# The S5 gate of a hybrid decoder layer: its products and tanh in pass 1 instead of pass 2

**Trace summary.** How to read it: one execution, slowest core, us unless ns; L and a number is a source line. 1 busy time by engine, 2 the same in 40 slices (tenths; PEclk the granted TensorE clock), 3 DMA queues, 4 the chain that set the end, 5 groups by cost and what they waited for, 6 DMA issues and landing times.

```text
span 1177.4 us, 31682 instructions; the slowest of 8 cores (1161.9 to 1177.4 us)
## 1 busy us (share of the span) xinstructions
PE 1024.4 (87%) x12315; PEld 758.8 (64%) x12388; DVE 536.6 (46%) x1032; ACT 399.5 (34%) x880; POOL 258.3 (22%) x266
## 2 busy tenths in 40 slices
PE   0448879777688689999999997999999999999997
PEld 0325446555454668888888795677777777777773
DVE  3523776757568647674544420233332222322222
ACT  1215377754454324443344351122212212111110
POOL 1724334533434224241222210000000000000000
PEclk9979899887899989999999999999999999999998
DMA  9985378962873945434985599312221221222100
GB/s 174 170 151 117 81 147 156 203 123 54 172 125 82 201 110 157 145 102 125 214 189 154 149 209 219 86 52 92 86 94 66 64 65 64 71 68 73 53 29 36
DMA packets 115922, 139.21 MB, mean 118 GB/s; under 512 B 53032, under 2 KB 74152, under 8 KB 115776
## 3 DMA queue, kind: packets, MB, share of 16 engines
q0 software_dynamic: 26608, 45.62, 24.6%
q1 hardware_dynamic: 84272, 84.88, 24.5%
q10 hardware_dynamic: 4896, 6.69, 1.6%
HBM read 144.23 MB, written 38.54 MB: 155 GB/s over the span
## 4 chain that ended last, share of the span: by engine, by line
PE 65%; DMA 11%; DVE 9%; POOL 6%; issue 5%; another core or an unknown queue 1%; ACT 1%; DVEq 0%; SPq 0%; POOLq 0%; ACTq 0%
PE PS L1061 18%; PE PS L1075 17%; PE PS L954 5%; PE PS L932 5%; PE PS L914 5%; DMA arena<-w_down 4%; POOL arena L2024 3%; PE PS L999 2%; PE PS L980 2%; DMA arena<-ysd 2%; DMA ysd<-arena 2%; DMA arena<-xin 2%; DVE arena L1431 2%; PE PS L641 2%; PE PS L621 2%
## 5 line engine op out<-in xcount | busy, mean ns | idle before, releaser
L1061 PEld LDWEIGHTS PS<-arena 128*128 128x128 bf16 x4352 | 244.3, 98 | 3.5
L1061 PE MATMUL PS<-arena 128*128 128x128 bf16 x4352 | 245.8, 219 | 0.0
L1075 PE MATMUL PS<-arena 128*128 128x512 bf16 x931 | 205.7, 379 | 1.5
L1075 PEld LDWEIGHTS PS<-arena 128*128 128x128 bf16 x960 | 93.3, 98 | 110.0
L1390 ACT ACTIVATE arena<-PS 128x512 bf16<-128x512 f32 x136 | 77.7, 594 | 125.7 <-PE PS L1061 85.7
L1147 ACT ACTIVATE arena<-PS,arena 128x128 bf16<-128x128 bf16 x256 | 92.9, 476 | 69.5 <-PE PS L595 54.5
L2210 POOL TENSOR_TENSOR arena<-arena 128x1 f32<-128x1 f32 x17 | 9.3, 549 | 476.9 <-DVE arena L1962 465.2
L1928 DVE TENSOR_TENSOR arena<-arena 128x512 bf16<-128x512 bf16 x136 | 56.3, 423 | 113.2 <-ACT arena L1390 112.3
L1955 DVE TENSOR_TENSOR arena<-PS,arena 128x1024 f32<-128x1024 f32 x16 | 19.6, 1224 | 187.4 <-PE PS L1075 171.2
L1398 ACT ACTIVATE arena<-arena 128x1024 bf16<-128x1024 f32 x16 | 16.9, 1057 | 252.9 <-DVE arena L1958 252.9
L641 PE MATMUL PS<-arena 128*128 128x512 bf16 x266 | 64.2, 397 | 17.3 <-ACT arena L1258 17.0
(11 more groups left out here) (200 smaller groups left out, 1504.6 us busy)
## 6 DMA issues: line engine op xcount, KB each, us to landing
arena<-xin SPq DMA_DIRECT2D x34, 512.0 KB, 7.7
x1d<-arena SPq DMA_DIRECT2D x17, 512.0 KB, 4.7
arena<-x1d SPq DMA_DIRECT2D x17, 512.0 KB, 4.3
arena<-w_in POOLq DMA_DIRECT2D x4, 2048.0 KB, 29.3
arena<-w_ada POOLq DMA_DIRECT2D x8, 1024.0 KB, 13.8
arena<-w_up POOLq DMA_DIRECT2D x8, 1024.0 KB, 13.4
arena<-w_down POOLq DMA_DIRECT2D x4, 2048.0 KB, 44.3
yout<-arena SPq DMA_DIRECT2D x16, 512.0 KB, 2.9
```

Source lines behind the costliest of these rows:

```text
L1061: ins = e.matmul(bank(2 + i % 4)[:, fi * 128:(fi + 1) * 128], lhsT=wup[k][:, f * 128:(f + 1) * 128], rhs=hT2[T % 2][:, k, :], start=k == 0 ...
L1075: ins = e.matmul(bank(b + hf), lhsT=hid2[T % 2][:, f, :], rhs=wdn(f)[:, hf * 512:(hf + 1) * 512], start=i == 0, stop=i == 31)
```

**Starting point.**

| what | value |
| --- | --- |
| median time of 3 executions | 1178.94 us (1178.92 to 1179.91) |
| span of the profiled execution, slowest core | 1177.4 us |
| spans of the 8 cores in it | 1161.9 to 1177.4 us |
| TensorE busy (matmul) over the span | 1024.4 us, 87% |
| VectorE, ScalarE, GpSimd busy | 536.6, 399.5, 258.3 us |
| first matmul of the q and k projections to the first gate matmul (pass 1) | about 80 to 386.2 us |
| first gate matmul to the last matmul of the output projection (pass 2) | 386.2 to 678.6 us |
| MLP (pass 3) | from there to the end |
| TensorE's waits for the masked scores (VectorE L1633) before the retention's products L705, between 81 and 386 us | 15.7 us in 8 waits, at most 3.2 |
| TensorE's wait for an S5 result on its way through HBM (DMA), before L848, same stretch | 8.8 us, once |
| one tile of pass 2, in the timeline: VectorE starts on the S5 branch's products (L1872) / SyncE issues the next load of x | 610.59 / 617.54 us |
| median from issue to landing of a 256 KB load of hT, issued right after a load of x: between 440 and 550 us / between 550 and 740 us | 5.2 / 10.6 us |

**Computes.**

```python
h = rms_norm(x, norm1_g) * (1 + sc1) + sh1            # sh1, sc1, gt1, sh2, sc2, gt2 from silu(c) @ w_ada + b_ada
z = jnp.einsum('bld,de->ble', h, w_in)                # 1024 -> 4608 columns
q, k, v, g, u, gate_r, gate_s = jnp.split(z, IN_SPLITS, axis=-1)   # 4 x 512, 512, 1024, 1024
...                                                   # rotary on q and k
ret, r_new = retention(q, k, v, r0)                   # chunks of 128, 4 heads
ret = rms_normalize(ret) * jax.nn.silu(g)
ssm, s_re, s_im = s5(u, s0_re, s0_im, ...)            # diagonal complex scan
ssm = jax.nn.gelu(ssm)
ssm = ssm * jax.nn.sigmoid(jnp.einsum('blc,ce->ble', ssm, w_glu))
branch_r = jnp.einsum('blc,cd->bld', ret, w_br)
branch_s = jnp.einsum('blc,cd->bld', ssm, w_bs)
merged = jax.nn.sigmoid(gate_r) * branch_r + jax.nn.sigmoid(gate_s) * branch_s
x = x + gt1 * jnp.einsum('bld,de->ble', merged, w_out)
h2 = rms_norm(x, norm2_g) * (1 + sc2) + sh2
ff = jnp.einsum('blf,fd->bld', jnp.square(jax.nn.relu(jnp.einsum('bld,df->blf', h2, w_up))), w_down)
x = x + gt2 * ff
y = rms_norm(x, norm_f_g)
```

**Patch.** For tiles 3 to 16 (TG = 3) the 64 matmuls of gate_s run in pass 1, from the hT that is in SBUF there: the first half into bank 2, ahead of the previous tile's retention products, the second half into bank 6, at the end of the iteration. ScalarE makes their tanh (ts_1) into a staging tile, which is stored to HBM (tsd, 256 KB a tile) on ScalarE's queue; pass 2 loads it into tsb, a single buffer, once the merge of the tile before has read it. Tiles 0 to 2 keep the gate in pass 2. In pass 2 branch_s then takes banks 2 and 3 and gate_r alone banks 0 and 1. The gate's weights (wGs) are loaded at the start, and those of gate_r (wGr) at T = 12. The eight modulation blocks run at T = 1 to 8 instead of 2 to 7, 10 and 11, in another order, with their bias rows in the output tiles; the decode retention states (R0b) are loaded in two halves at T = 7 and 8 instead of whole at T = 6. The loads of w_down wait for the last gate_r instead of the last gate_s.

```diff
--- before.py
+++ after.py
...
+    tsd = dint("tsd", [NT, 128, D], BF16)
...
+        wGs = AR.alloc([8, 1024], BF16)
         adaB = [AR.alloc([8, 512], BF16) for _ in range(2)]
+        AR.at(R_G + 16 * KB)
         R0b = AR.alloc([16, 4, 128], BF16)
-        AR.at(R_G)
-        wG = AR.alloc([8, 2048], BF16)
+        AR.at(R_G + 16 * KB)
+        wGr = AR.alloc([8, 1024], BF16)
...
-        AR.at(SPEC + 5 * KB)
-        dI = AR.alloc([512], F32)
...
+        dI = Rf.rearrange("p a b -> p (a b)")
...
+        AR.at(R_S5)
...
-        AR.at(R_G + 16 * KB)
-        gts = [AR.alloc([512], F32) for _ in range(2)]
-        gtb = [AR.alloc([512], F32) for _ in range(4)]
+        AR.at(S5W + 26 * KB)
+        gts = [masks[1].rearrange("p a b -> p (a b)"), AR.alloc([512], F32)]
+
+        def ts1_of(T):
+            if T < 12:
+                return ssm.rearrange("p a b -> p (a b)")[:, 0:1024]
+            return ssmg[1].rearrange("p a b -> p (a b)")[:, 0:1024]
...
-        MB_IT = {2: 0, 3: 1, 4: 2, 5: 3, 6: 4, 7: 5, 10: 6, 11: 7}
+        MB_IT = {1 + i: i for i in range(8)}
+
+        TG = 3
+
+        def n_g1(T):
+
+            return 2 * (T - TG)
+
+        def n_g2(T):
+
+            return 2 * (NT - TG + T)
...
                         if j == 0:
                             e.wait_ge(r_vb, T)
+                            if T - 1 >= TG:
+                                e.wait_ge(p_ts, n_g1(T - 1) + 1)
                         else:
...
+                if T - 1 >= TG:
+                    e.wait_ge(p_ts, n_g1(T - 1) + 2)
...
+            def gate_1(T, hh):
+                hT = hT2[T % 2]
+                e.wait_ge(d_wG, 16)
+                if hh == 0:
+                    e.wait_ge(r_vb, T + 1)
+                else:
+                    e.wait_ge(r_uT, T + 1)
+                b = 2 if hh == 0 else 6
+                for mi in range(4):
+                    m = hh * 4 + mi
+                    for k in range(8):
+                        ins = e.matmul(bank(b)[:, mi * 128:(mi + 1) * 128], lhsT=wGs[:, k, m * 128:(m + 1) * 128], rhs=hT[:, k, :], start=k == 0, stop=k == 7)
+                ins.then_inc(p_gs, 1)
...
-                    e.wait_ge(d_R0b, 16)
+                    e.wait_ge(d_R0b, 32)
...
-                if j < 4:
+                if j in (0, 1, 4, 5):
...
-                e.wait_ge(r_vb, PD + 5)
+                e.wait_ge(p_ts, n_g1(PD + 4) + 1)
...
+                if T >= TG:
+                    gate_1(T, 0)
...
-                    e.wait_ge(r_vb, T + 1)
+                    e.wait_ge(p_ts, n_g1(T) + 1)
...
+                if T >= TG:
+                    gate_1(T, 1)
...
                 for hh in range(2):
-                    if T >= 1:
+                    if T >= TG + 1:
+                        e.wait_ge(p_tr, 2 * (T - 1) + 1 + hh)
+                        if s_begun(16 + T) is not None:
+                            e.wait_ge(s_Dc, 2 * s_begun(16 + T) + 1 + hh)
+                    elif T >= 1:
                         e.wait_ge(p_ms, 2 * (T - 1) + 1 + hh)
...
+                            ins = e.matmul(bank(hh)[:, mi * 128:(mi + 1) * 128], lhsT=wGr[:, k, m * 128:(m + 1) * 128], rhs=hT[:, k, :], start=k == 0, stop=k == 7)
...
-                    e.wait_ge(p_tr, 2 * T + 1 + hh)
+                    if T < TG:
+                        e.wait_ge(p_tr, 2 * T + 1 + hh)
+                    elif T == TG:
+                        e.wait_ge(p_ts, n_g2(TG - 1) + 1 + hh)
+                    else:
+                        e.wait_ge(p_ms, 2 * (T - 1) + 1 + hh)
+                    b = hh if T < TG else 2 + hh
                     for mi in range(4):
...
+                            ins = e.matmul(bank(b)[:, mi * 128:(mi + 1) * 128], lhsT=wbs[:, cb[kc], m * 128:(m + 1) * 128], rhs=rhs[kc], start=kc == 0, stop=kc == 3)
...
-                gate_s(T)
+                if T < TG:
+                    gate_s(T)
...
                     for hh in range(2):
-                        e.wait_ge(p_ts, 2 * T + 1 + hh)
-                    state_S5(s_begun(it), 2)
+                        if T < TG:
+                            e.wait_ge(p_ts, n_g2(T) + 1 + hh)
+                        else:
+                            e.wait_ge(p_tr, 2 * T + 1 + hh)
+                    state_S5(s_begun(it), 2 if T < TG else 0)
...
-                        e.wait_ge(p_ts, 2 * NT)
+                        e.wait_ge(p_ms, 2 * NT)
...
+                if T - 2 >= TG:
+                    e.wait_ge(p_gs, n_g1(T - 2) + 2)
...
+                if T == PD:
+                    e.wait_ge(d_gts[1], 32)
...
+            def ts_1(T, hh):
+                e.wait_ge(p_gs, n_g1(T) + hh + 1)
+                if hh == 0:
+                    if T == TG:
+                        e.wait_ge(t_dve, N_CL)
+                        e.wait_ge(t_K, 8)
+                    else:
+                        e.wait_ge(d_tss, 16 * (T - TG))
+                    if T == 12:
+                        e.wait_ge(e_st, 4)
+                c = slice(hh * 512, hh * 512 + 512)
+                e.activation(out=ts1_of(T)[:, c], in_=bank(2 if hh == 0 else 6), func=AF.Tanh, scale=0.5).then_inc(p_ts, 1)
+
+            def store_ts(T):
+                e.wait_ge(p_ts, n_g1(T) + 2)
+                e.dma_start(out=tsd[T], in_=ts1_of(T)).then_inc(d_tss, 16)
...
+                if T >= TG:
+                    ts_1(T, 0)
...
+                if T >= TG:
+                    ts_1(T, 1)
+                    store_ts(T)
...
-                ts_2(T)
+                if T < TG:
+                    ts_2(T)
...
-                if j < 4:
-
-                    e.wait_ge(d_gtb, 64)
-                    if j >= 2:
-                        e.wait_ge(d_gts[j % 2], 16)
-                    e.tensor_tensor(out=gts[j % 2][0:17], in0=bank(7)[0:17, :], in1=gtb[j][0:17], op=ADD).then_inc(m_evB, 1)
+                if j in (0, 1, 4, 5):
+
+                    e.wait_ge(d_gtb, 32 if j < 2 else 64)
+                    e.tensor_tensor(out=gts[j % 2][0:17], in0=bank(7)[0:17, :], in1=gts[j % 2][0:17], op=ADD).then_inc(m_evB, 1)
...
                         e.wait_ge(n_hT, NT + PD + 1)
-                    e.wait_ge(p_ts, 2 * T + 1 + hh)
+                    if T < TG:
+                        e.wait_ge(p_ts, n_g2(T) + 1 + hh)
+                    else:
+                        e.wait_ge(d_tsl, 16 * (T - TG + 2))
                     if T >= 1:
...
-                    b = bank(hh).rearrange("p (a b) -> p a b", a=4)
+                    b = bank(hh if T < TG else 2 + hh).rearrange("p (a b) -> p a b", a=4)
...
+                    if u == 1 and m == 0:
+                        e.wait_ge(d_tss, 16 * (NT - TG))
...
-                c0 = (2048, 2560, 5120, 5632, 3072, 3584, 4096, 4608)[j]
+                c0 = (2048, 2560, 3072, 3584, 5120, 5632, 4096, 4608)[j]
...
             load_adaB(1)
+            cast_load(e, wGs, w_in, d_wG, 3584, 4608)
...
+                    if T == PD:
+                        e.wait_ge(d_gts[1], 32)
...
-                if 2 <= T <= 5:
-                    load_adaB(T)
-                if T in (8, 9):
-                    load_adaB(T - 2)
+                if 1 <= T <= 6:
+                    load_adaB(T + 1)
                 if T == 7:
                     e.wait_ge(d_kd, 32)
                     cast_load(e, wglu, w_glu, d_wglu)
-                if T == 6:
-                    e.wait_ge(d_gts[0], 32)
-                    e.wait_ge(d_gts[1], 32)
-                    e.dma_start(out=R0b.rearrange("p b h e -> p (b h e)"), in_=sret.rearrange("p b c -> p (b c)"), max_dma_last_dim=4096).then_inc(d_R0b, 16)
+                if T in (7, 8):
+                    e.wait_ge(m_mmB, T)
+                    s8 = slice(8 * (T - 7), 8 * (T - 7) + 8)
+                    e.dma_start(out=R0b[:, s8].rearrange("p b h e -> p (b h e)"), in_=sret[:, s8].rearrange("p b c -> p (b c)"), max_dma_last_dim=4096).then_inc(d_R0b, 16)
                 if T == 12:
-                    e.wait_ge(m_mmB, 8)
                     e.wait_ge(r_oT, 1)
-                    e.wait_ge(d_gts[0], 32)
-                    e.wait_ge(d_gts[1], 32)
-                    cast_load(e, wG[:, :, 0:1024], w_in, d_wG, 2560, 3584)
-                if T == 13:
-                    cast_load(e, wG[:, :, 1024:2048], w_in, d_wG, 3584, 4608)
+                    cast_load(e, wGr, w_in, d_wG, 2560, 3584)
...
-            e.wait_ge(p_gs, 2 * NT)
+            e.wait_ge(p_gr, 2 * NT)
...
-            for j, c0 in enumerate((2048, 2560, 5120, 5632)):
-                e.dma_start(out=gtb[j][0:17], in_=b_row[:, c0:c0 + 512].partition_broadcast(17)).then_inc(d_gtb, 16)
+            def load_gtb(j):
+                c0 = (2048, 2560, 5120, 5632)[j]
+                e.dma_start(out=gts[j % 2][0:17], in_=b_row[:, c0:c0 + 512].partition_broadcast(17)).then_inc(d_gtb, 16)
+
+            load_gtb(0)
+            load_gtb(1)
...
-                    e.wait_ge(m_evB, j + 1)
+                    e.wait_ge(m_evB, j + 3)
...
```

(62 more changed lines are left out.)

**Effect.** New time over old: 1.0121, so slower.

The changed kernel takes 1193.78 us (median of 4 executions), the kernel before 1178.93 us beside it. The ratio is 1.0121 with a 95% interval of 1.0099 to 1.0144: 1.2% slower. One of the four executions took 1301.84 us with half of the chip at a lower clock; such slow executions, which the kernel before has too, are left out of all ratios and medians of spans here. In a later comparison the ratio was 1.0097 (1.0060 to 1.0135). The profiled execution of the changed kernel took 1193.25 us, and the span of its slowest core is 1191.7 us; before the span was 1177.4 us.

A forecast was written before the change was run, and what follows sets the result against it. TensorE was taken to bound pass 2, where fourteen tiles lose 50.0 us of gate; pass 2 gives 32 us, pass 1 costs 20, so 12 us faster: 1167 us, between 1148 and 1187.

The forecast's parts named there:

- TensorE bounds pass 2: Pass 2: the chain of waits stays on TensorE's matmuls; the S5 gate is 3.57 of a tile's 15.48 us.
- The load of the stored tanh makes a loop: Pass 2: the single tanh buffer makes a tile's loop about 12.6 us early, 17.6 late, above the old period.
- Shorter DMA queues ease the loop: Late pass 2: the loop eases; some 10 us gained from seven tiles beside w_up, 7 from the last two.
- The first five tiles give 18 us: Early pass 2: 18 us gained from the first five tiles whose gate moves.
- Pass 1 grows by 20 us: Pass 1: the moved gate products lengthen it by 20 us (8 to 35).
- Idle time and the clock: Pass 1: about 60% of the 50 us goes into TensorE's idle time and a clock that rises.
- w_down's loads, started earlier and with less time for their traffic, take 3 us off: End of pass 2: TensorE still waits for w_down; 3 us off the gain for DMA traffic with less time.
- The strongest way to the other side: Late tiles run at the load's 17.6 us loop, giving nothing; pass 1 takes 35 us: 1192 us; slower given 0.20.

**Why the prediction was wrong.**

The forecast was 1167 us, faster by 12 us; measured were 1193.78 us, slower by 15. The main cause is one loop in pass 2: the stored tanh has a single buffer, and its load was issued behind SyncE's wait for VectorE's normalised x. With that load alone issued ahead of the load of x, nothing else changed, the kernel took 1174.47 us (ratio 0.9919 to the kernel before) where the changed kernel beside it took 1196.07 us (1.0097). With a second buffer instead, it took 1177.99 us (0.9937), and with no load at all 1175.31 us (0.9932, its outputs then made from an old tanh). Against the changed kernel's ratio (1.0097 beside the first, 1.0121 in its first runs for the other two) each takes out 21 to 22 us; against 1.0097 the other two take out 19 to 20. With the loop the changed kernel loses about 15 us ahead of pass 2's first output projection and gets 2.6 us back behind it in the median core; without it, it gets 21 to 23 us back.

- *TensorE bounds pass 2, and the gate is 3.57 us of a tile's 15.48.* Right for the kernel before; in the late tiles of the changed kernel it no longer holds, with TensorE idle for 34 of 138 us. At a granted clock of 1.00 the 64 products took 3.57 us before and after, 55.8 ns each. By the Trainium skill, "TensorE: Matmul & The Clock Gate", Part 1, back-to-back matmuls of 128 columns start every 55.6 ns at 2.4 GHz; the trace agrees.
- *The load of the stored tanh makes a loop of about 12.6 us a tile early in pass 2 and 17.6 us late.* Right in size where the loop shows: in the late tiles the changed kernel's loads follow each other every 17.15 and 17.45 us. The late value came from the merge-to-issue time of 7.0 us and the landing of 10.6 us, both read in the kernel before.
- *Shorter DMA queues ease the loop, so the seven tiles beside the loads of w_up still give 10 us, and the last two 7.* This is the step that failed. Nine late tiles were put at 17 us of gain, and the stretch from 555 us to the MLP lost 14 us (138 against 124). The landing didn't get shorter: 10.2 us for the tanh, 10.7 for hT where it had been 10.6. The DMA engines moved 168 GB/s from 555 us on, where they had moved 172. A loop of 17.6 us against a tile of 15.48 loses 2.1 us a tile, some 15 us over seven tiles; the sum booked a gain in its place.
- *The first five tiles give 18 us.* Too much, the term was mis-sized: up to 555 us the gain was 11 us over six tiles. The step missing in the sum was what else the gate's products covered. ScalarE's eight operations that empty the transposes' bank (2.91 us) ran under them; now the retention branch waits for that bank, 19.1 us in 13 waits in the changed kernel and 19.0 in the one with two buffers. So even without the load's loop pass 2 shrinks by 20.8 us (262.1 to 241.3, median core) and not by 50.0. Between first output projection and MLP on the slowest cores, TensorE's busy time fell by 42.8 us (257.44 to 214.60; part of the remaining products ran at a lower clock, 0.97 instead of 1.00), and its waits rose from 2.8 us to 28.4: the 19.0 for the drain, 6.6 once behind a late store of h2, and 2.8 for the merge. Moving gate_r to cover the drain gave nothing: the wait went to the merge, and the kernel took 1182.72 us where that with two buffers took 1177.99.
- *Pass 1 grows by 20 us.* Right in direction and near in size. In the profiled executions the first gate_r product came 4.8 us later on the slowest core (386.2 to 391.0) and 18.2 us later in the median (372.4 to 390.6). From the spans of all executions the growth ahead of pass 2's first output projection is about 15 us, an estimate: with one buffer the median core's span was 12.6 us longer than before while pass 2 behind that point gave 2.6, with two buffers it was 6.2 shorter while pass 2 gave 20.8. With the layout and the block timing alone changed and no gate moved, the kernel took 1186.67 us (ratio 1.0023, 1.0003 to 1.0043) and the median core's span grew by 3.5 us. Idle time and the clock did take most of the 50 us: on the slowest cores the waits for masked scores fell from 15.7 us to 6.7, a wait of 8.8 us for an S5 result went away, and the granted clock rose from 0.88 to 0.97.
- *w_down's loads, started earlier and with less time for their traffic, take 3 us off.* As a loss of 3 us beyond pass 2 it didn't show; the end is as before. The last w_down wait in the chain starts 14.1 us later than before (699.05 against 684.97), as pass 2's end does (692.9 against 678.8), and lasts 49.35 us against 49.37.
- *The strongest way to the other side, late tiles at the load's loop and 35 us for pass 1, 1192 us.* It named the loop, and its time was within 2 us of the measured one, but that was luck. It put 35 us into pass 1, of which about 15 came; it had the late tiles give nothing, though a loop of 17.6 us against 15.48 loses; and its gain of 22 us in pass 2 was in fact 14 us lost against 11 gained on the slowest core.

**What to carry to other kernels.**

A value that is spilled and reloaded brings a loop of its own: reader, issue, landing. Work its period out at the busiest stage of the DMA engines (here 6.9 + 10.4 us against a tile of 13.5), and if it exceeds the tile, issue the load right behind its reader or give it a second buffer; here the order of two lines in the issuing engine's program decided between 1.0097 and 0.9919. Work that is taken from the engine that sets the pace was also covering other engines' latencies, so before its removal is booked in full, look in the timeline for what runs under it: here 50.0 us of products were worth 20.8 us in pass 2. By the Trainium skill, "Trainium Kernel Development and Optimization", Best Practices, one should double-buffer to overlap DMA with compute; the kernel with two buffers agrees with 22 us, and the one with the earlier issue shows that one buffer can do when the loop fits into the tile.

**What the runs showed of the hardware.**

In pass 1 the clock gave back part of what the added products took. With TensorE busy 216.34 of 266 us the mean granted clock was 0.88 of full speed, a mean over its two levels of 1.2 and 2.4 GHz; with 251.53 of 271 us it was 0.97, and 50.0 us of products added only 35.2 us to the busy time. With no gate moved it stayed at 0.87 (219.15 of 267 us busy). In the late part of pass 2 it went the other way: with TensorE idle for 34 of 138 us the granted clock fell from 1.00 to 0.93, and with two buffers it was 0.96 (99.56 of 119 us busy). By the Trainium skill, "TensorE: Matmul & The Clock Gate", Part 1, the clock gate follows how busy the engine has been; the trace agrees.

A load landed later while another queue was busy: 256 KB of hT, issued by SyncE, landed in 5.2 us before 550 us and in 10.6 after it, while GpSimd's queue loaded w_up; the tanh's 256 KB took 4.6 us before 555 us and 10.2 after. By the Trainium skill, "DMA: Bandwidth & Descriptors", Issuing engines are not separate DMA queues, transfers started by different engines run on the same 16 DMA engines and interleave; the trace agrees.
